# Stores of hT, the retention output and the S5 outputs issued from ScalarE's queue instead of SyncE's

## The edit

Three helper functions move from the program of SP to that of ScalarE (ACT), with the same waits, the same transfers and the same semaphores. ACT calls each behind work of its own. The store of hT of tile T+1 comes behind the copy of q and k (`qkT_1`) of tile T-1, the store of the retention output behind `uT_1`, that of the S5 output right behind its GELU. One wait on `d_rts[0]` is added to SP's list, in the branch of `it` 18.

```diff
@@ act_program
+            def store_hT(T):
+                e.wait_ge(n_hT, T + 1)
+                e.dma_start(out=hTd[T], in_=hT2[T % 2]...).then_inc(d_hTs[T % 2], 16)
+            def store_ret(T):
+                e.wait_ge(r_retT, T + 1)
+                e.dma_start(out=retd[T], in_=retT2[T % 2]...).then_inc(d_rts[T % 2], 16)
+            def store_yg(s):
+                u, hf = s // 2, s % 2
+                e.wait_ge(s_gl, 2 * s + 2)
+                dst = ysd[u].rearrange("(q g) p n -> q p g n", q=2)
+                e.dma_start(out=dst[hf], in_=yg...).then_inc(d_yw, 16)
             hT_1(0)
+            store_hT(0)
             for T in range(NT):
...
                     qkT_1(T - 1)
+                if T + 1 < NT:
+                    store_hT(T + 1)
...
                 uT_1(T)
+                if T >= 2:
+                    store_ret(T - 2)
...
                     gelu_S5(s_ended(T), 2)
+                    store_yg(s_ended(T))
...
                 ts_2(T)
                 if T == 0:
+                    store_ret(15)
+                if T == 1:
+                    store_ret(16)
...
                     gelu_S5(s_ended(it), 4)
+                    store_yg(s_ended(it))
@@ sp_program (the three functions and all their calls leave it)
-            store_hT(0)
             for T in range(NT):
                 if T + 3 < NT + 2:
                     load_x(T + 3)
-                if T + 1 < NT:
-                    store_hT(T + 1)
                 if T + 2 < NT:
                     load_rot(T + 2)
-                if T >= 2:
-                    store_ret(T - 2)
...
-                if s_ended(T) is not None:
-                    store_yg(s_ended(T))
...
                 if it == 17:
-                    store_ret(15)
                     load_ssm(1)
...
                 if it == 18:
-                    store_ret(16)
...
                     e.wait_ge(d_rts[1], 16 * 8)
+                    e.wait_ge(d_rts[0], 16 * 9)
...
-                if s_ended(it) is not None:
-                    store_yg(s_ended(it))
```

More of the change, by code:

```diff
@@ L1194, in front2_hT @@
                     front_hT(NT + T, b, A2, sh2, h2T)
+            def store_hT(T):
+                e.wait_ge(n_hT, T + 1)
+                e.dma_start(out=hTd[T], in_=hT2[T % 2].rearrange("p a b -> p (a b)")).then_inc(d_hTs[T % 2], 16)
+            def store_ret(T):
+                e.wait_ge(r_retT, T + 1)
+                e.dma_start(out=retd[T], in_=retT2[T % 2].rearrange("p a b -> p (a b)")).then_inc(d_rts[T % 2], 16)
+            def store_yg(s):
+                u, hf = s // 2, s % 2
+                e.wait_ge(s_gl, 2 * s + 2)
+                dst = ysd[u].rearrange("(q g) p n -> q p g n", q=2)
+                e.dma_start(out=dst[hf], in_=yg.rearrange("p h (g n) -> p (h g) n", g=8)).then_inc(d_yw, 16)
             front_sq(0)
@@ L1294, in act_program @@
                 if T == 0:
+                    store_ret(15)
+                if T == 1:
+                    store_ret(16)
+                if T == 0:
                     squares_1(16)
@@ L2097, in sp_program @@
                 e.dma_start(out=gtb[j][0:17], in_=b_row[:, c0:c0 + 512].partition_broadcast(17)).then_inc(d_gtb, 16)
[L2099 to L2105, removed]
             def store_uT(u):
@@ L2121, in load_U8 @@
                 e.dma_start(out=U8[hf].rearrange("p h g n -> p (h g) n"), in_=src[hf]).then_inc(d_U8[hf], 16)
[L2123 to L2127, removed]
             def load_ssm(u):
```

## The computation

```python
h = rms_norm(x, norm1_g) * (1 + sc1) + sh1
q, k, v, g, u, gate_r, gate_s = split(h @ w_in)
ret, r_new = retention(rotary(q), rotary(k), v, r0)      # chunks of 128, a state per head
ret = rms_normalize(ret) * silu(g)
ssm, s_re, s_im = s5(u, ...)                             # diagonal state space model
ssm = gelu(ssm); ssm = ssm * sigmoid(ssm @ w_glu)
merged = sigmoid(gate_r) * (ret @ w_br) + sigmoid(gate_s) * (ssm @ w_bs)
x = x + gt1 * (merged @ w_out)
h2 = rms_norm(x, norm2_g) * (1 + sc2) + sh2
x = x + gt2 * (square(relu(h2 @ w_up)) @ w_down)
y = rms_norm(x, norm_f_g)
```

## Baseline

| | |
|---|---|
| median of 3 runs | 1289.55 us |
| profiled execution | 1294.97 us |
| its span, slowest core | 1293.4 us (cores: 1268.3 to 1293.4) |
| PE (matmul) busy | 1047.6 us, 81% |
| DVE busy | 525.4 us, 41% |
| ACT busy | 399.2 us, 31% |
| POOL busy | 250.8 us, 19% |
| chain that ended last | PE 60%, DMA 16%, DVE 8%, issue 6%, ACT 3%, POOL 3% |
| mean DMA rate of the core | 114 GB/s |

### Its profile

How to read it: one execution, slowest core, us unless ns; L and a number is a source line. 1 busy time by engine, 2 the same in 40 slices (tenths; PEclk the granted TensorE clock), 3 DMA queues, 4 the chain that set the end, 5 groups by cost and what they waited for, 6 DMA issues and landing times.

```text
span 1293.4 us, 31741 instructions; the slowest of 8 cores (1268.3 to 1293.4 us)
## 1 busy us (share of the span) xinstructions
PE 1047.6 (81%) x12388; PEld 771.8 (60%) x12388; DVE 525.4 (41%) x1028; ACT 399.2 (31%) x878; POOL 250.8 (19%) x249
## 2 busy tenths in 40 slices
PE   0237985587897188898888999599999999999994
PEld 0114654355554177787767878287766777777662
DVE  2865543465675146554423432043222233222222
ACT  1205473274464033344333343022111122211110
POOL 1563533143333012321311130000000000000000
PEclk9969998788798599999988999799999999999998
DMA  9993669936942925333894359813121112222101
GB/s 176 200 143 83 139 148 135 197 107 114 230 126 50 171 83 140 88 116 116 155 209 140 116 118 206 167 42 116 62 71 59 58 59 76 81 62 71 58 26 41
DMA packets 135233, 147.25 MB, mean 114 GB/s; under 512 B 61080, under 2 KB 96408, under 8 KB 135088
## 3 DMA queue, kind: packets, MB, share of 16 engines
q1 hardware_dynamic: 101312, 99.62, 26.3%
q0 software_dynamic: 33776, 45.62, 23.7%
HBM read 152.29 MB, written 38.54 MB: 148 GB/s over the span
## 4 chain that ended last, share of the span: by engine, by line
PE 60%; DMA 16%; DVE 8%; issue 6%; ACT 3%; POOL 3%; another core or an unknown queue 2%; SPq 1%; DVEq 1%; ACTq 0%; POOLq 0%
PE PS L1020 17%; PE PS L1030 16%; PE PS L869 4%; DMA arena<-w_down 3%; PE PS L908 3%; DMA arena<-hTd 3%; PE PS L584 3%; PE PS L886 3%; DMA arena<-w_in 3%; PE PS L604 2%; DMA arena<-uTd 2%; DMA arena<-ysd 2%; PE PS L936 2%; PE PS L1044 1%
## 5 line engine op out<-in xcount | busy, mean ns | idle before, releaser
L1020 PEld LDWEIGHTS PS<-arena 128*128 128x128 bf16 x4352 | 245.0, 98 | 3.3
L1020 PE MATMUL PS<-arena 128*128 128x128 bf16 x4352 | 246.4, 219 | 0.0
L1030 PE MATMUL PS<-arena 128*128 128x512 bf16 x960 | 211.3, 381 | 0.0
L1030 PEld LDWEIGHTS PS<-arena 128*128 128x128 bf16 x960 | 93.8, 98 | 111.0 <-issue 2.2
L1846 DVE TENSOR_TENSOR arena<-PS,arena 128x1024 f32<-128x1024 f32 x17 | 20.8, 1224 | 229.3 <-PE PS L1030 185.8
L869 PE MATMUL PS<-arena 128*128 128x128 bf16 x1088 | 72.6, 234 | 49.2 <-DMA arena<-hTd 36.4
L1314 ACT ACTIVATE arena<-PS 128x512 bf16<-128x512 f32 x136 | 77.9, 595 | 111.2 <-PE PS L1020 74.7
L1322 ACT ACTIVATE arena<-arena 128x1024 bf16<-128x1024 f32 x17 | 18.0, 1058 | 301.7 <-DVE arena L1849 301.7
L2061 POOL TENSOR_TENSOR arena<-arena 128x1 f32<-128x1 f32 x17 | 9.3, 549 | 500.4 <-DVE arena L1853 500.4
L869 PEld LDWEIGHTS PS<-arena 128*128 128x128 bf16 x1088 | 69.7, 106 | 51.8 <-issue 51.8
L1097 ACT ACTIVATE arena<-PS,arena 128x128 bf16<-128x128 bf16 x256 | 93.3, 476 | 19.1 <-PE PS L557 11.7
(11 more groups left out here) (191 smaller groups left out, 1477.3 us busy)
## 6 DMA issues: line engine op xcount, KB each, us to landing
arena<-xin SPq DMA_DIRECT2D x34, 512.0 KB, 5.2
arena<-k_rot SPq DMA_DIRECT2D x17, 512.0 KB, 5.1
x1d<-arena SPq DMA_DIRECT2D x17, 512.0 KB, 3.2
arena<-x1d SPq DMA_DIRECT2D x17, 512.0 KB, 4.9
yout<-arena SPq DMA_DIRECT2D x17, 512.0 KB, 3.0
arena<-w_in POOLq DMA_DIRECT2D x4, 2048.0 KB, 29.3
arena<-w_ada POOLq DMA_DIRECT2D x8, 1024.0 KB, 11.8
arena<-w_up POOLq DMA_DIRECT2D x8, 1024.0 KB, 33.3
```

The source lines that it names most:

```text
L1020: ins = e.matmul(bank(2 + i % 4)[:, fi * 128:(fi + 1) * 128], lhsT=wup[k][:, f * 128:(f + 1) * 128], rhs=hT2[T % 2][:, k, :], start=k == 0 ...
L1030: ins = e.matmul(bank(6 + hf), lhsT=hid2[T % 2][:, f, :], rhs=wdn(f)[:, hf * 512:(hf + 1) * 512], start=i == 0, stop=i == 31)
```

## Forecast, written ahead of the run

TensorE was taken to bound most of the kernel, except the handover from stage 1 to 2, where it idles 32.44 us. Sum: 1289.5 - 20 + 3 = 1272.5 us, predicted as 1273 us, range 1260 to 1287.

## Measured

Change in run time: -1.3%.

| | before | after |
|---|---|---|
| median time | 1289.15 us (4 runs) | 1274.46 us (4 runs) |
| ratio, 95% interval | | 0.9873 [0.9837, 0.9910] |
| slowest core of the profiled execution | 1293.4 us (core 3) | 1270.3 us (core 2) |
| profiled execution's own time | 1294.97 us | 1271.82 us |

The kernel is 1.27% faster, about 16 us.

A forecast was written before the change was run, and what follows sets the result against it.

The forecast's parts named there:

- total of 20 us gained at the handover: Handover from stage 1 to 2: the 32 us wait for the first hT load goes, not all kept, leaving about 20 us.
- The main cause: Handover: without two stores waiting for ACT, SP issues the first hT load near 403 us, ahead of the weights, landing by 415.
- The queues are full because of the weights: Handover: POOL's weight loads from 411.33 us fill the queues, so the hT load takes 21.28 us to issue, 32.75 to land.
- Not all is kept, the second reload of hT lands near 446 to 449 us: Second tile: its hT load meets the weight traffic; if as late as the first, its gate starts then, not at 468.27 us.
- ScalarE's issues cost 3 us: Mostly stage 1: ACT issues 42 transfers at 0.32 to 0.37 us, 14 us in all, counted as 3 us.
- the way to a slower kernel: Stage 1: full queues hold up ACT's issues, a few 3 to 5 us blocks; with handover gain eaten by weight traffic, 1298 us.

## Review

### Why the prediction was right

It gave 1273 us with a range of 1260 to 1287, and 1274.46 us was measured. The direction, the place and the size hold. But the total of 20 us gained at the handover came out by luck: what the prediction took off, the second reload of hT, cost nothing, and other loads and a smaller gain made up for it.

**The main cause.** Between stages 1 and 2 TensorE waited 24.9 to 32.4 us, by core, for the first hT (the transposed input of a tile) to be loaded back. SyncE's list is worked off in order, and two stores in it that waited for ScalarE, of S5 output 3 at 403.73 us and of retention output 14 at 414.39 us, kept back a gather (U8, the input of an S5 half unit, fetched in small pieces) and the reload behind them until the weight loads of 411 us were under way. With the stores gone from that list, both loads go out ahead of the weights, as the prediction had said: the reload 8.2 to 8.7 us ahead, where it had put some 8. The wait is 4.5 us. Moving these two stores alone gave 0.9872 of the time before, the whole change 0.9873, and the other forty without them 1.0005.

**"The queues are full because of the weights": half right.** The prediction saw an issue of 21.28 us and laid it to POOL's weight traffic. With the weights held back until the reload had landed, the wait for it was indeed 7.3 us or less. But so it was, nearly, with the weights left where they were and only the gather put behind the reloads: 6.8 to 10.1 us. The wait takes both together. Nor is it the 256 KB: the reload of the retention output took 28 to 31 us when it stood behind the gather, and 9 to 13 us behind a plain load of 256 KB. The gather took 25 to 33 us on the eight cores when issued behind the weight loads and 2.9 to 5.7 us when issued ahead of them; SyncE's next issue behind such a late gather then took 12.0 to 24.1 us over all kernels that had one, whichever transfer that was (hT, the retention output, or the row of gt1). By the code its 256 KB go in 2,048 runs of 128 bytes. The prediction had treated the gather only as a thing that came first.

The Trainium skill bears on this in *DMA: Bandwidth & Descriptors*, "Queues, rings and completion order": each DMA engine takes turns between the queues that have work for it, a packet at a time. From that one can infer that a transfer in small pieces gets less done in each turn than one in large pieces. The traces agree in the durations, beside the weights 25 to 33 us for the gather and 8.0 to 11.3 us for a plain 256 KB; no run here shows the turns themselves.

**"Not all is kept, the second reload of hT lands near 446 to 449 us": wrong in what, too large in size.** This was the term of -20 us, 32 less 12. In the trace after, the second reload was issued at 422.85 us, met the weights without a gather ahead of it, and landed 16.0 us later, at 438.9 us (14.2 to 17.5 us by core). Nothing waited for it: the second tile's gate started at 446.61 us, after 0.99 us of waiting for DVE. That this lies in the foreseen 446 to 449 us is luck. What gave some of the gain back was the S5 output reload and `w_out`, which TensorE waited for 1.28 and 2.30 us on the slowest core and 3.5 to 5.9 us together on all eight, where it had waited for no load there before; the stretch up to the first output projection grew by 4.9 us (cores' medians). The handover gained 25.8 us and kept 20.9 of it. The prediction's 20 came out because the wait that ended was also smaller in most cores than the 32.44 us of the slowest core, and because the floor of 4.5 us, DVE's own work for the S5 half unit, had been left out of it.

**"ScalarE's issues cost 3 us": not settled, and an issue that blocks ScalarE did occur.** The prediction counted 14 us of issues, put 3 us of them on the critical path, and named as the way to a slower kernel that an issue of ScalarE is itself held up, by 3 to 5 us several times in stage 1. The 42 issues took 14.3 to 18.5 us by core. All but at most one of a core took 0.33 to 0.43 us, one at 438.32 us in the thick of the weight traffic included. But one store of hT in stage 1 took 1.47 to 4.46 us on five cores, and on the core with 4.46 us TensorE then stood for 1.93 us. With forty stores moved it was 0.97 to 6.12 us on six cores, and TensorE stood for 0.74 to 3.59 us on four. So the feared mechanism is real, but it came once a core and not several times. Why that one store is slow isn't shown; stores on SyncE had been slow too, up to 3.91 us before the change. The net of moving forty stores was 0.05% of the time, within -0.14% to +0.24%. That bounds the net cost at 3.1 us and doesn't settle it, since a gain on SyncE's side may hide a cost on ScalarE's. Stage 1 ended 3.6 us later after than before (median of the cores), but only 1.1 us later in the run with forty stores moved, whose long issues went up to 6.12 us, so that isn't evidence for a cost.

**It isn't the engine.** Hoisting the reload over the two stores within SyncE's own list gave 0.9925 and ended the gate's wait just as well (4.5 us). It kept less because the retention reload then stood behind the late gather, and TensorE waited 11.2 to 13.8 us for it. The Trainium skill says, in the same page's "Issuing engines are not separate DMA queues", that transfers from several engines share the same 16 DMA engines and issuing from more of them saves only issue time. The run with forty stores moved agrees (1.0005); what the two others saved is the waiting of a list in program order, a thing apart from bandwidth.

What stays open: how the 1.27% of the slowest core's time divides over the cores, whose medians moved by 19.4 us (1.5%), whether ScalarE's issues cost something under 3 us net, and why one of them is slow.

### What to carry to other kernels

In a list that issues transfers in order, look for a store whose wait for a compute engine stands ahead of a load that the next stage begins with, and move that store or hoist the load; here two stores of 42 carried the whole gain. Find the transfer in many small pieces and put it ahead of the bulk loads or behind everything urgent, since whatever is issued right behind it waits with it. When a wait for one load goes, read which load comes next: here it took back a fifth.

### What the runs showed of the hardware

- A gather of 256 KB in small pieces, issued from SyncE 2 to 7 us after the first of three casting loads from GpSimd (4 MB in all), took 25 to 33 us to land, and SyncE's next issue lasted 12.0 to 24.1 us (eight cores of four kernels). A plain load of 256 KB in the same place landed 8.0 to 11.3 us after its issue, which itself took 0.34 to 0.65 us. Without the weights in flight the gather took 2.9 to 6.3 us.
- The long issue is not tied to the transfer that shows it: the same reload of hT took 21.28 us to issue behind the gather, and 0.55 us ahead of it.
- An issue from ScalarE is mostly short, 0.33 to 0.43 us, but one store of 256 KB in stage 1 took up to 4.46 us after the change and up to 6.12 us with forty stores moved, with no gather on ScalarE's queue.
- TensorE's granted clock fell to its lower level (0.50, 1.2 GHz) after it had gone idle in the long wait; at the first gate after, behind a wait of 4.53 us, the mean grant was still 0.71 to 0.72 from 424 to 436 us, and 1.00 only then. So the shorter wait gave back little of the clock at once: the first gate's 64 matmuls took 6.51 us before and 6.55 us after on the slowest cores, and 6.0 and 5.2 us by the median of the eight, against 3.73 us for the second tile's. Core 3 before, then core 2 after, by stretches of 6 us: length, busy time of PE, PEld, DVE, ACT, POOL, granted clock, DMA share, GB/s.

```profile
423.00:429.00 6.00, 0.00 (x0) 0.00 (x0) 1.59 (x4) 0.00 (x0) 0.00 (x0) 0.50 1.10 155
435.00:441.00 6.00, 0.00 (x0) 0.00 (x0) 0.00 (x0) 0.00 (x0) 0.00 (x0) 0.50 1.12 190
```

```profile
424.00:430.00 6.00, 2.64 (x26) 2.67 (x27) 4.12 (x13) 0.85 (x2) 3.42 (x3) 0.71 1.05 203
430.00:436.00 6.00, 6.00 (x82) 6.00 (x81) 1.23 (x1) 2.59 (x4) 0.00 (x0) 0.72 1.08 207
```
